# Where ScalarE copies the high half of the fourth weight block in a hybrid encoder layer

**Trace summary.** One profiled execution on the slowest core, in us unless ns is written; L12 is line 12 of the kernel. 1 busy time (PEld: TensorE's weight loads), 2 busy tenths in 40 slices (PEclk: granted clock), 3 DMA queues, 4 the chain that ended last, 5 costly groups with the idle time before them and its releaser, 6 DMA issues.

```text
span 487.6 us, 8621 instructions; the slowest of 8 cores (484.0 to 487.6 us)
## 1 busy us (share of the span) xinstructions
PE 468.4 (96%) x3240; PEld 434.5 (89%) x3240; DVE 260.4 (53%) x656; ACT 178.0 (37%) x401; POOL 74.0 (15%) x120
## 2 busy tenths in 40 slices
PE   4997999999999999999988999999999999999997
PEld 3874999999999889989756878999999999999997
DVE  1846379588864676887585465212454544450100
ACT  3745045422532455864464243123322322220000
POOL 2025025322434100133012000000000000000100
PEclk9997999999999999999988999999999999999999
DMA  7944011111865336555202232456776767677820
GB/s 215 319 162 107 0 45 45 43 44 31 264 203 186 126 121 183 174 165 173 74 2 60 92 115 98 138 185 206 222 228 217 231 222 217 222 223 239 237 77 14
DMA packets 20169, 72.26 MB, mean 148 GB/s; under 512 B 2572, under 2 KB 2972, under 8 KB 20000
## 3 DMA queue, kind: packets, MB, share of 16 engines
q1 hardware_dynamic: 18576, 66.61, 42.4%
q0 software_dynamic: 1552, 5.10, 4.0%
HBM read 70.99 MB, written 0.72 MB: 147 GB/s over the span
## 4 chain that ended last, share of the span: by engine, by line
PE 87%; DVE 6%; DMA 2%; issue 2%; ACT 2%; POOL 0%; SPq 0%; DVEq 0%; ACTq 0%
PE banks L367 50%; PE banks L350 6%; PE banks L351 6%; PE banks L352 6%; DMA xs<-in_x 2%; PE banks L468 2%; PE banks L659 2%; PE banks L503 2%; PE banks L640 2%; PE banks L648 2%; PE banks L486 1%; DVE sm L1410 1%; PE banks L394 1%; PE banks L414 1%; PE banks L601 1%
## 5 line engine op out<-in xcount | busy, mean ns | idle before, releaser
L367 PE MATMUL banks<-acts_f,w_all 128*128 128x174 f32 (+2 forms) x1696 | 265.8, 316 | 1.8 <-ACT acts_f L996 1.8
L367 PEld LDWEIGHTS banks<-acts_f,w_all 128*128 128x128 f32 x1696 | 255.8, 190 | 9.3 <-issue 3.5
L350 PE MATMUL banks<-acts,w_hi 128*128 128x346 f32 (+3 forms) x192 | 63.6, 331 | 1.0 <-DVE acts L1057 1.0
L351 PE MATMUL banks<-acts,w_hi 128*128 128x346 f32 (+3 forms) x192 | 62.1, 323 | 0.0
L352 PE MATMUL banks<-acts,w_lo 128*128 128x346 f32 (+3 forms) x192 | 62.0, 323 | 0.0
L1480 DVE TENSOR_TENSOR u_raw<-banks,r 128x174 f32<-128x174 f32 x44 | 14.9, 339 | 54.8 <-PE banks L367 50.4
L350 PEld LDWEIGHTS banks<-acts,w_hi 128*128 128x128 f32 x192 | 36.2, 189 | 3.4 <-DVE acts L1057 2.5
L1095 DVE SCALAR_TENSOR_TENSOR c_out<-c_in,cv,c_out 128x1034 f32<-128x1034 f32 x24 | 34.9, 1453 | 4.3 <-ACT c_out L823 3.7
L351 PEld LDWEIGHTS banks<-acts,w_hi 128*128 128x128 f32 x192 | 36.3, 189 | 0.3
L352 PEld LDWEIGHTS banks<-acts,w_lo 128*128 128x128 f32 x192 | 36.2, 189 | 0.3
L1511 DVE TENSOR_TENSOR y_out<-banks,x 128x172 f32<-128x172 f32 x8 | 2.7, 336 | 45.6 <-PE banks L367 41.3
(11 more groups left out here) (217 smaller groups left out, 612.8 us busy)
## 6 DMA issues: line engine op xcount, KB each, us to landing
w_all<-in_weights SPq DMA_DIRECT2D x118, 512.0 KB, 4.5
xs<-in_x SPq DMA_DIRECT2D x8, 518.0 KB, 13.1
rows<-scratch_rows POOLq DMA_DIRECT2D x1, 1392.0 KB, 9.7
m_raw<-in_mem POOLq DMA_DIRECT2D x8, 128.0 KB, 5.2
x<-in_x POOLq DMA_DIRECT2D x1, 696.0 KB, 6.0
out<-y_out POOLq DMA_DIRECT2D x7, 86.0 KB, 3.8
rope<-in_rope POOLq DMA_DIRECT2D x1, 430.0 KB, 3.6
mats<-in_mats SPq DMA_DIRECT2D x1, 256.0 KB, 12.9
```

The costliest lines, as they stand in the source:

```text
L350: T.matmul(o, w_hi[:, c % RING, j], h, start=first, stop=False)
L351: T.matmul(o, w_hi[:, c % RING, j], l, start=False, stop=False)
L367: return T.matmul(o, w_all[:, slot(c), j * P:(j + 1) * P], moving, start=first, stop=final)
```

**Starting point.**

| what | value |
|---|---|
| time, median of 3 | 490.19 us (489.86 to 490.86) |
| profiled execution, its own time | 489.43 us |
| its span, slowest core (6) | 487.6 us |
| spans of all cores | 484.0 to 487.6 us |
| granted TensorE clock by core | 0.986 to 0.993 |
| PE busy | 468.4 us (96%) |
| DVE / ACT / POOL busy | 260.4 / 178.0 / 74.0 us |
| chain that ended last | PE 87%, DVE 6%, DMA 2%, ACT 2%, issue 2% |

**Reference program.**

```
h = RMSNorm(x); p = h @ w_in
A: windowed attention (16 query, 4 key heads), QK-norm, rotary
B: bidirectional Mamba-2 scan: silu(conv5(x, B, C)), dt = softplus(dt_raw + bias),
   forward and backward chunked scans, D skip, silu(z) gate, RMSNorm
C: cross-attention of 4 heads into 256 RMS-normalised memory tokens
x = x + concat(A, B, C) @ w_out
x = x + w_down( silu(g) * u ), [g, u] = conv3(RMSNorm(x) @ w_ffn_up)
```

**Modification.** ScalarE's copy of the high half of block 3 stands ahead of the copies of the group sums in its list, and not behind the roots. Nothing else is changed.

```diff
                 A.activation(a_neg[:, :], a_neg[:, :], ACT.Exp).then_inc(S["a_exp"], 1)
+                high(3)
                 for j, (a, b) in enumerate(CUTS):
                     act.wait_ge(S["square_groups"], 4 + j)
                     ps = banks.tensor[:, banks.by_name["x_ms", j]]
                     A.activation(sums[:, a:b], ps[:, 0:b - a], ACT.Copy, scale=1.0 / GROUP).then_inc(S["parts"], 1)
                 for j, (a, b) in enumerate(CUTS):
                     inverse_root(rstd[:, a:b], ("x_ms", j), b - a).then_inc(S["rstd"], 1)
-                high(3)
                 def conv_start(u):
```

**Forecast.** Near 40 us a chain through ScalarE, VectorE and TensorE was taken to bound the kernel. 490.2 less 3.4 (hole) to 6.0 (with 2.6 of clock), about 5.0 for the slowest core, gave 485.2 us, range 483.6 to 487.0.

**After the run.** Run time went down by 1.1%.

The changed kernel takes 486.77 us (median of 5 runs) against 490.25 us for the kernel before, a ratio of 0.9894 with a 95% interval of 0.9864 to 0.9924. Two of these five runs (514.07 and 535.68 us) were slow ones, with a lower clock on one die, and count in the median but not in the ratio; the median of the other three is 485.76 us. Timed again beside the experiments, the changed kernel took 485.31 us (4 runs) against 490.62 us, a ratio of 0.9871 (0.9845 to 0.9898). The ratios are estimates of their own and a little lower than those of the medians (0.9908 and 0.9892), which lie inside the same intervals.

A forecast was written before the change was run, and what follows sets the result against it.

The forecast's parts named there:

- The hole of 3.4 us closes: Before line 468's step-size products: bank free near 37.6, before TensorE asks at 38.29, so its 3.40 us wait goes.
- The copy costs nothing in its new place: ScalarE's copy, about 1.0 us, fits a 4.16 us gap ahead of the copies of the sums, which shouldn't be late.
- The clock gives back 2.6 us more on core 6: Behind the hole: 48 step-size products at full clock take about 7.5 us instead of 10.10, 2.6 us more gained.
- The sum for the slowest core, about 5.0 us: Whole kernel: of gains from 3.4 to 6.0 us, about 5.0 for the slowest core, 490.2 to 485.2 us.
- 6.0 for core 6: Whole span of core 6: the 3.4 us hole plus 2.6 us from the clock, 6.0 us gained.
- Core 0 gains 3.4 us only and is then among the slowest: Core 0 had the same hole without the low clock, so it gains 3.4 us only and counts among the slowest.
- Little is given back by waits: Behind the products: the VectorE and GpSimd step-size chain moves with them, TensorE stays busy to 110 us; little lost.
- The clock falls later instead: Strongest way to no gain: clock falls in two later stretches on the slowest core, 2.6 us each, ending at 490.4.

**Why the prediction was right.**

**The main cause.** TensorE waited 3.40 us, in the kernel before, for a PSUM bank that VectorE emptied late, because VectorE stood in its list at the low half of a weight block, for which it had idled 10.04 us until ScalarE had made the high half. With the high half made early, the low half is made early too, and VectorE is free when the reciprocal root comes that it needs to empty the bank. TensorE no longer waits, and its next 48 products no longer run at the low clock that the wait had brought. With ScalarE's list as before and only VectorE's low half moved behind the emptying of the banks, the kernel took 485.94 us, against 485.31 for the change and 490.62 before. With ScalarE's early copy kept, but VectorE made to wait for the third root and then to make the low half ahead of the banks, TensorE waited 2.46 us and the kernel took 488.91 us. The early copy is therefore only one way of getting VectorE to the bank in time.

**The hole of 3.4 us closes: right.** The bank was said to come free about 0.6 us after the first root, before TensorE asks for it. On core 6 the root ended at 38.19, the bank was read by 38.88, and TensorE came at 39.39. No core waits there any more. The Trainium skill, "PSUM — Partial Sum Buffer", section "Engine vs sequencer instructions", says of three of the engines that "ScalarE/VectorE/GpSimdE queues are strict FIFO"; the trace agrees: three bank reads, whose roots had all ended by 38.85 us on core 6, stood behind one low half that ended at 41.06.

**The copy costs nothing in its new place: right.** Its block had landed, it took 1.05 us in ScalarE's gap, and 3.28 us of idle time remained ahead of the copies of the sums on core 6.

**The clock gives back 2.6 us more on core 6: right in kind, slightly large.** The 48 products had been put at 7.5 us at full clock. The products behind the hole had run at a granted clock of 0.50, which is 1.2 GHz, and took 10.10 us; now they run at 1.00, 2.4 GHz, and take 7.73 us, so 2.37 us. That idleness was the reason is shown by the run in which dummy products filled the hole: the products started as late as before or a little later, took 7.7 us on all eight cores, and the kernel gained 1.4 us (489.23 against 490.62). Why one core in eight kept the full clock through the same hole stays open. The Trainium skill, "TensorE: Matmul & The Clock Gate", section "What's actually happening", says that "the default state is throttled, and activity releases the throttle"; the trace agrees at the hole, with 1.00 before it, 0.77 over it and 0.50 behind it; it does not where the clock fell behind 24 small products with TensorE never idle, as told below.

**The sum for the slowest core, about 5.0 us: right within the spread of the runs, but in part by luck.** 490.62 less 485.31 is 5.3 us in the second measurement, 490.25 less 485.76 is 4.5 us in the first; 485.2 us had been forecast. The 5.0 had been set between 6.0 for core 6 and 3.4 for core 0, the one core whose products had kept the full clock and which was said to count among the slowest afterwards.

**Core 0 gains 3.4 us only and is then among the slowest: wrong.** It went from 486.8 to 480.3 us, 6.5 us less. The hole gave 3.4 of these; the rest, 3.1 us, came behind the products. Its windows behind the 24 small products of line 476, and around 250 us, before and then after:

```profile
58.90:64.00 5.10, 5.10 (x24) 5.10 (x24) 4.31 (x12) 2.72 (x3) 0.00 (x0) 0.67 0.02 5
245.00:270.00 25.00, 21.40 (x170) 17.04 (x172) 15.64 (x58) 12.61 (x41) 5.22 (x9) 0.86 0.10 30
...
53.50:60.00 6.50, 6.50 (x54) 6.47 (x54) 4.31 (x11) 2.72 (x3) 0.00 (x0) 1.00 0.01 4
245.00:270.00 25.00, 22.56 (x202) 18.17 (x201) 15.46 (x59) 11.27 (x36) 3.39 (x7) 0.93 0.22 70
```

At 0.67 and 0.86 this core lost 1.7 and 3.5 us in the kernel before, at 0.93 it lost 1.8 us after. The forecast for core 0 had been made from its clock at the hole alone.

**On core 6 the sum closes, at 4.6 us and not at the 6.0 forecast for it.** 3.40 of the hole and 2.37 of the clock are 5.77 us; TensorE came to the products 1.10 us later in this execution (39.39 against 38.29), which leaves 4.67, and the span fell from 487.6 to 483.0 us. Most of that 1.10 us belongs to the execution rather than to the change: over the eight cores the median arrival is 38.5 us after against 38.3 before, and single cores lie between 37.7 and 39.5 before and 38.2 and 39.4 after.

**Little is given back by waits: right. The clock falls later instead: it did on some cores, as it had before on others.** The work behind the products was said to move along with them. Taken from the end of the 48 products to the end of the span, less half of the time in which the clock stood at 0.50, it takes 432.2 to 432.8 us on the eight cores before and 432.4 to 432.9 after, in the mean 0.1 us more. The other half, what the clock cost behind the products, was 0 to 5.1 us by core before (mean 2.2), and 0.1 to 3.7 and 0 to 5.1 us in the two profiles of the changed kernel (mean 2.6 in both). At the products themselves the eight cores gained 1.8 us in the mean, so about 0.4 of that was lost again later. Cores 3, 4 and 5, which had lost most at the products before and 0.2 us at most behind them, lost 3.4, 1.7 and 3.4 us behind them after, and gained 3.0 to 3.6 us in all. Core 3 between 245 and 270 us, before and after:

```profile
245.00:270.00 25.00, 21.22 (x197) 15.51 (x194) 18.16 (x66) 15.39 (x52) 5.20 (x9) 1.00 0.15 45
245.00:270.00 25.00, 21.89 (x197) 17.61 (x195) 15.07 (x55) 11.51 (x36) 3.40 (x7) 0.93 0.18 52
```

An earlier such place lies behind the 24 small products of line 476, where the clock fell on cores 2 and 3 in the changed kernel and on core 0 alone before. The windows of core 2 after, one of its two slowest, over those products and behind them:

```profile
54.60:56.60 2.00, 2.00 (x25) 1.97 (x26) 0.54 (x2) 0.00 (x0) 0.00 (x0) 1.00 0.00 0
56.60:60.00 3.40, 3.40 (x13) 3.40 (x14) 2.83 (x7) 2.26 (x3) 0.00 (x0) 0.55 0.03 7
```

At 0.55 over 3.40 us core 2 loses (1 - 0.55) x 3.40 = 1.5 us in them. When the changed kernel was profiled again, three cores (0, 4 and 6) had 0.87 between 47 and 60 us. Since the time is that of the slowest core, such losses weigh fully even if few cores have them. But they are not why core 6 gained 4.6 us and not 5.8: it kept 1.00 there, and lost 3.6 us behind the products before and 3.4 after; what it lacks is the 1.10 us by which TensorE came later. Whether the change makes such falls more frequent is not shown; how often each core has them over many executions was not measured.

**What to carry to other kernels.**

When an engine with a fixed order of work holds an item that isn't ready, look at what stands behind it, not at who needs the item: here TensorE first used block 3 at 47.0 us, 7.6 us after it asked for the bank (39.47, with the low half moved back), and the bank it wanted at once. Either make the item ready earlier on its producer (485.31 us) or move it behind the release on its consumer (485.94 us); each alone was enough. Price a hole in TensorE's work with the clock behind it: this one was 3.4 us of waiting and up to 2.6 us of slow products (10.34 against 7.73 us on core 3), and filling it with dummy work got back 1.4 us of the time without closing it.

**What the runs showed of the hardware that was not expected.**

A hole of 2.46 us was enough to lower the clock, but on four of eight cores only; one of 3.40 us did it on seven of eight, and without an idle hole the same products took 7.7 us on all eight, in each of three profiled kernels (the changed one, the one with VectorE's low half moved back, and the one with the hole filled). And the clock also fell with TensorE busy the whole time, to 1.2 GHz for some 3.4 us behind 24 products of 16 columns that took 2.01 us, on two cores of eight in one profile of the changed kernel, three in the other and one in the kernel before. That these small products are the reason was not tested. A look at one core can't tell such a loss or its absence; the windows of all eight have to be read:

```profile
53.20:55.30 2.10, 2.10 (x26) 2.04 (x26) 0.53 (x2) 0.00 (x0) 0.00 (x0) 1.00 0.00 0
55.30:59.00 3.70, 3.70 (x14) 3.70 (x15) 3.10 (x8) 2.55 (x3) 0.00 (x0) 0.54 0.02 7
```

These are the windows of core 0 in the second profile of the changed kernel, over line 476 and behind it: TensorE is busy in every microsecond of both, and runs 14 products in 3.70 us in the second.
